# A searched order for the middle of a hybrid attention and retention layer, one weight matrix asked for in steps, and one gate product moved

### Which function is being tuned?

```python
    h = rmsnorm(x, norm_g) @ w_in
    qa, ka, va, za, qb, kb, vb, zb, ga, gb = jnp.split(h, _split_points(), axis=-1)
    ...
    oa = (rmsnorm(oa, subln_g) * (1.0 - lam_init)).reshape(B, T, W_A) * jax.nn.silu(za)
    ob = rmsnorm(ob).reshape(B, T, W_B) * jax.nn.silu(zb)
    m = ga * (oa @ w_oa) + gb * (ob @ w_ob)
    return x + m @ w_out
```

```python
    s = jnp.where(allowed[None, None, None], s, -jnp.inf)
    p = jax.nn.softmax(s, axis=-1)
    a = p[:, :, 0] - lam * p[:, :, 1]
    return jnp.einsum('bhqk,bkhe->bqhe', a.astype(v.dtype), v)
```

```python
    s = jnp.einsum('bnthd,bnshd->bnhts', qc, kc) * d_intra
    intra = jnp.einsum('bnhts,bnshe->bnthe', s, vc)
    u = jnp.einsum('bnshd,bnshe,hs->nbhde', kc, vc, zeta)
    ...
    cross = jnp.einsum('bnthd,nbhde,ht->bnthe', qc, r_before, xi)
    o = (intra + cross).reshape(B, T, H_B, DV_B)
```

### Which lines change?

Three things. The order of the middle no longer comes from one pass: after each group of two steps up to 40 partial orders (courses) are kept, each extended by 0 to 3 filling products at three places of the group, with or without a gate product first; a course carries its own modelled clocks of five engines, and those with the least modelled waste of TensorE stay. The four pieces of the retention gate's weights (rz) are asked for one by one, behind the products rk of block 0, rq of heads 0 and 2 of block 0, and rv of block 0, no longer all behind the last projection. TensorE computes the first gate product, of block 14, ahead of the last two transposes of the projections (qtr, ktr); the other engines' order there is as before. The diff, cut; the old planning code that goes is left out.

```diff
-HOP_US = 0.1
-TURN_US = 0.2
-AHEAD_US = 8.0
-ROOT_US = 3.8
-LATER_US = 1.0
-TURN_DMA_US = 1.5
-TURN_LANDS_US = 2.5
+LATER_US = 0.6
+AHEAD_US = 9.0
+FIRST_TURN_US = 5.0
+KEPT = 40
+FILLS = [(a, b, c) for a in range(4) for b in range(2) for c in range(3) if a + b + c <= 3]
+
...
+    SEM = 0.2
+    ON_PE = {"act": 0.25, "dve": 0.24}
+    PE_US = {"za": 1.73, "rk": 1.73, "rv": 1.73, "rz": 1.73, "rq": 0.875, "rs": 0.224, "ru": 0.224, "ro": 0.455, "sf": 0.0}
+    HALF_US = {"rq": 0.25, "za": 1.06, "rk": 1.06, "rv": 1.06, "rz": 1.06}
+    EXP_US = {3: 0.782, 2: 0.569, 1: 0.36, 4: 1.0}
+    ROOT_US = 3.45
...
+    def pe(self, us, by_rows, *inputs):
+        t = max((self.now["pe"],) + inputs)
+        if by_rows != self.by_rows:
+            t += 0.095
+            self.by_rows = by_rows
+        self.now["pe"] = t + us
+        return t + us + 0.1
...
+    def values(self, step, pt, last):
+        u, j = step
+        us = 0.23 if u[0] == "s" else 0.115 * self.blocks(u, j)
+        inputs = [self.at("exp", u, j), self.at("vc", u)]
+        if j == Plan.unit_steps(u)[0]:
+            inputs.append(self.at("sums"))
+        self.made["pv", u, j] = t = self.pe(us, False, *inputs)
+        self.useful += us
+        if last and u[0] == "s" and u[1] < 7:
+            self.made["vc", ("s", u[1] + 1)] = self.on("pool", 1.28, t) + 6.0
...
+    def rk(self, b, bk):
+        t = self.pe(self.fill_us(("rk", b)), False, self.at("bank", bk))
+        t = self.on("dve", 0.6, t, self.at("ru_mm", b - 1))
+        self.made["bank", bk] = t + self.ON_PE["dve"]
+        self.made["kbT", b] = self.turn(2.6 if b else FIRST_TURN_US, t + 0.3, self.at("rs_mm", b - 1))
+        if b == 0:
+            self.on("pool", 0.63)
...
+    def rs(self, b, bk):
+        t = self.pe(0.224, False, self.at("bank", bk), self.at("kbT", b), self.at("qbT", (b + 1) // 2, 3))
+        self.made["rs_mm", b] = t
+        self.made["bank", bk] = self.made["sd", b] = self.on("dve", 0.6, t, self.at("ro_mm", b - 1)) + self.ON_PE["dve"]
...
+    def waste(self):
+        return self.clocks.now["pe"] - self.filled - self.clocks.useful
...
+    def settle(self):
+        while self.later:
+            item = min(self.later, key=self.ready)
+            if self.ready(item) + LATER_US > max(self.clocks.now["pe"], self.clocks.now["dve"]):
+                return
+            self.emit(item)
...
+        self.step(*f, 6 + self.nfill % 2)
+        self.nfill += 1
+        if f[0] == "rz":
+            self.later += (("gated_b", f[1]),)
+        if f[0] == "za" and not self.gates:
+            self.step("load_gates0")
+        if f in Plan.BEFORE_RZ:
+            self.step("load_rz", f)
+        if f in Plan.EARLY_GATE:
+            self.step("load_gate1", Plan.EARLY_GATE.index(f))
+        self.filled += Clocks.fill_us(f)
...
+    def put_next(self, base, gate_first, share):
+
+        self.settle()
+        if self.floats and self.clocks.at("sums") + 4.0 < self.clocks.now["pe"]:
+            f = self.floats[0]
+            self.floats = self.floats[1:]
+            self.put(f)
+        if self.gates and (gate_first or self.gates[0][0] <= share or self.base >= len(base)):
+            self.put_gates([self.gates[0][1]])
+        elif self.base < len(base):
+            self.base += 1
+            self.put(base[self.base - 1])
+        else:
+            return False
+        return True
...
+        self.add("za_front", TILES[5][0], 7)
...
+    BEFORE_RZ = (("rk", 0), ("rq", 0, 0), ("rq", 0, 2), ("rv", 0))
...
+        whole_fill = sum(map(Clocks.fill_us, base + [("za", b) for _, b in gates]))
+        groups = [seq[n:n + 2] for n in range(0, len(seq), 2)]
+        first = Course(tuple(sorted(gates)))
+        first.nfill = 1
+        first.put_gates(TILES[seq[0][0][1]])
+
+        def score(course, k):
+            course.step("scores", *[(s, (2 * k + i) % 2, (2 * k + i) % 3) for i, s in enumerate(groups[k])])
+
+        score(first, 0)
+        kept = [first]
+        for k, group in enumerate(groups):
+            tried = []
+            for course in kept:
+                for before, between, inside in FILLS:
+                    for gate_first in (False, True):
+                        if gate_first and (before + between + inside == 0 or not course.gates
+                                           or course.gates[0][0] > course.stepped / whole + 0.25):
+                            continue
+                        new = course.copy()
+                        if self.pass_group(new, groups, k, base, (before, between, inside), gate_first, whole, score):
+                            ahead = new.filled - whole_fill * new.stepped / whole
+                            if k <= 3 or k == len(groups) - 1 or -4.0 <= ahead <= AHEAD_US:
+                                tried.append(new)
+            tried.sort(key=Course.waste)
+            kept, like = [], {}
+            for course in tried:
+                key = (course.base, len(course.gates))
+                like[key] = like.get(key, 0) + 1
+                if like[key] <= 3 and len(kept) < KEPT:
+                    kept.append(course)
+        for course in kept:
+            while course.put_next(base, False, 1.0):
+                pass
+        best = min(kept, key=lambda course: course.clocks.now["pe"])
+        self.steps += best.steps()
+        for i, (fb, t) in enumerate(self.gate_order()[:2]):
+            best.tail = None
+            best.settle()
+            self.steps += best.steps()
+            self.add("gate_in", fb, t, i)
+            best.clocks.now["pe"] += 3.4
+        best.tail = None
+        while best.later:
+            best.emit(min(best.later, key=best.ready))
+        self.steps += best.steps()
...
+    def pass_group(self, course, groups, k, base, fills, gate_first, whole, score):
+
+        before, between, inside = fills
+        group = groups[k]
+        share = course.stepped / whole
+        for ahead, what in ((3, "turn_keys"), (0, "load_keys")):
+            for u, j in groups[k + ahead] if k + ahead < len(groups) else ():
+                if u[0] == "s" and u[1] < 8 and j == 0:
+                    course.step(what, u[1])
+        for u, j in group:
+            if u[0] == "p" and j == self.unit_steps(u)[-1]:
+                course.put_gates(TILES[u[1]])
+        for n in range(before):
+            if not course.put_next(base, gate_first and n == 0, share):
                 return False
+        course.settle()
+        if k + 1 < len(groups):
+            score(course, k + 1)
+        for n in range(between):
+            if not course.put_next(base, gate_first and before == 0, share):
                 return False
+        for i, (u, j) in enumerate(group):
+            if i:
+                for n in range(inside):
+                    if not course.put_next(base, gate_first and before + between + n == 0, share):
+                        return False
+                course.settle()
+            course.stepped += self.step_cost(u, j)
+            last = j == self.unit_steps(u)[-1]
+            course.step("values", (u, j), (2 * k + i) % 3, last)
+            if last:
+                if u[0] == "p":
+                    course.settle_a()
+                    course.order_a += (u,)
+                course.step("finish", u)
+                if u[0] == "p":
+                    course.later += (("squares", u),)
+                elif u[1] == 8:
+                    course.floats += (("sf", 0),)
+        return True
...
         def za(b, bk):
+            if b != TILES[5][0]:
+                za_front(b, bk)
+
+        def za_front(b, bk):
...
-                while pieces:
+                while pieces[0][0] != "rz":
...
+        def load_rz(f):
+            e.wait_ge(*at(f[0] + "_mm", *f[1:]))
+            load_piece()
```

More of the change, by code:

```diff
@@ L138, with __init__, copy, fill_us @@
 FIRST_PIECE = 2
-HOP_US = 0.1
-TURN_US = 0.2
-AHEAD_US = 8.0
-ROOT_US = 3.8
-LATER_US = 1.0
-TURN_DMA_US = 1.5
-TURN_LANDS_US = 2.5
+LATER_US = 0.6
[3 more added lines that the diff above has]
+FILLS = [(a, b, c) for a in range(4) for b in range(2) for c in range(3) if a + b + c <= 3]
+class Clocks:
+    SEM = 0.2
[4 more added lines that the diff above has]
+    ROOT_US = 3.45
+    def __init__(self):
+        self.now = {"pe": 0.0, "act": 0.0, "dve": 0.0, "pool": 0.0, "sp": 0.0}
+        self.made = {}
+        self.by_rows = False
+        self.useful = 0.0
+        self.exps, self.normed, self.gated = (), (), ()
+    def copy(self):
+        other = Clocks.__new__(Clocks)
+        other.now, other.made = dict(self.now), dict(self.made)
+        other.by_rows, other.useful = self.by_rows, self.useful
+        other.exps, other.normed, other.gated = self.exps, self.normed, self.gated
+        return other
+    @staticmethod
+    def fill_us(f):
+        if f[1] == 0 and f[0] in Clocks.HALF_US:
+            return Clocks.HALF_US[f[0]]
+        return Clocks.PE_US[f[0]]
+    def at(self, *key):
+        return self.made.get(key, 0.0)
```

(250 more changed lines are left out.)

24 lines of the change are left out of this document (3 added, 21 removed).

### What does the profiler show before the change?

How to read it: one execution, slowest core, us unless ns; L and a number is a source line. 1 busy time by engine, 2 the same in 40 slices (tenths; PEclk the granted TensorE clock), 3 DMA queues, 4 the chain that set the end, 5 groups by cost and what they waited for, 6 DMA issues and landing times.

```text
span 708.2 us, 16479 instructions; the slowest of 8 cores (701.1 to 708.2 us)
## 1 busy us (share of the span) xinstructions
PE 654.2 (92%) x5110; PEld 368.7 (52%) x5110; DVE 331.4 (47%) x945; ACT 366.9 (52%) x726; POOL 223.1 (32%) x588
## 2 busy tenths in 40 slices
PE   3879999869998998899899988999999999999997
PEld 1344555346565655556555555654444545666643
DVE  2585877414454454545545675564222233322244
ACT  3375666456777766768667776762222201233200
POOL 2064445601433414234322254344322201222210
PEclk9999999998999999999999999999999999999999
DMA  8957997693748647535650425244950089400024
GB/s 167 163 144 200 216 229 177 139 141 58 109 54 86 85 65 90 67 69 65 89 79 16 88 40 74 50 72 100 166 105 0 1 264 263 143 1 1 1 105 148
DMA packets 85335, 73.15 MB, mean 103 GB/s; under 512 B 63297, under 2 KB 65473, under 8 KB 84610
## 3 DMA queue, kind: packets, MB, share of 16 engines
q0 software_dynamic: 23568, 25.33, 26.9%
q1 hardware_dynamic: 61682, 46.77, 26.4%
HBM read 68.77 MB, written 17.83 MB: 122 GB/s over the span
## 4 chain that ended last, share of the span: by engine, by line
PE 72%; ACT 7%; issue 7%; DVE 6%; DMA 4%; POOL 3%; SPq 0%; DVEq 0%; POOLq 0%; ACTq 0%
PE psall L788 13%; PE psall L816 8%; PE psall L1011 8%; PE psall L1035 8%; PE psall L1017 8%; PE psall L1047 8%; PE psall L918 7%; PE psall L878 4%; ACT TMP L1154 3%; PE psall L947 2%; DMA TMP<-TMP 2%; PE psall L860 1%; DMA v_p<-TMP 1%; DVE TMP L1480 1%; PE psall L804 1%
## 5 line engine op out<-in xcount | busy, mean ns | idle before, releaser
L1154 ACT ACTIVATE TMP<-psall,consts 128x768 bf16<-128x768 f32 (+2 forms) x204 | 159.4, 829 | 43.3 <-PE psall L878 24.9
L1542 DVE SCALAR_TENSOR_TENSOR TMP<-TMP,psall 128x512 f32<-128x512 f32 (+2 forms) x80 | 47.3, 594 | 111.3 <-PE psall L1035 58.1
L816 PE MATMUL psall<-WA,XNT 128*128 128x512 bf16 (+1 forms) x432 | 94.0, 385 | 5.2 <-DVE XNT L1286 4.4
L788 PE MATMUL psall<-WB,XNT 128*128 128x512 bf16 (+1 forms) x432 | 96.0, 374 | 0.4 <-DVE TMP L1379 0.3
L1766 POOL TENSOR_TENSOR KVQ<-TMP 128x512 bf16<-128x512 f32 (+2 forms) x40 | 43.5, 1090 | 141.8 <-DVE TMP L1542 141.8
L918 PE MATMUL psall<-KVQ,TMP 128*128 128x129 bf16 x1088 | 82.4, 222 | 6.2 <-DVE TMP L1480 4.7
L1220 ACT ACTIVATE TMP<-psall,consts 128x512 f32<-128x512 f32 (+2 forms) x40 | 24.5, 613 | 116.5 <-PE psall L1011 86.9
L918 PEld LDWEIGHTS psall<-KVQ,TMP 128*128 128x128 bf16 x1088 | 64.9, 99 | 24.7 <-issue 23.3
L816 PEld LDWEIGHTS psall<-WA,XNT 128*128 128x128 bf16 (+1 forms) x432 | 40.1, 104 | 49.6 <-issue 10.3
L878 PE MATMUL psall<-KVQ 64*128 64x384 bf16 (+2 forms) x408 | 53.6, 312 | 8.4 <-ACT TMP L1154 6.7
L788 PEld LDWEIGHTS psall<-WB,XNT 128*128 128x128 bf16 (+1 forms) x432 | 38.6, 101 | 37.4 <-issue 4.2
(11 more groups left out here) (157 smaller groups left out, 990.4 us busy)
## 6 DMA issues: line engine op xcount, KB each, us to landing
OAB<-x_p SPq DMA_DIRECT2D x15, 512.0 KB, 9.2
y_p<-KVQ SPq DMA_DIRECT2D x24, 256.0 KB, 2.7
WB<-w_in POOLq DMA_DIRECT2D x20, 256.0 KB, 8.0
KVQ<-x_p SPq DMA_DIRECT2D x9, 512.0 KB, 5.4
k_p<-TMP SPq DMA_DIRECT2D x16, 256.0 KB, 3.6
v_p<-TMP SPq DMA_DIRECT2D x16, 256.0 KB, 6.4
WA<-ck POOLq DMA_DIRECT2D x8, 512.0 KB, 6.3
WA<-cv POOLq DMA_DIRECT2D x8, 512.0 KB, 8.1
```

What stands on the lines that cost most here:

```text
L788: ins = e.matmul(dst, lhsT=XNT[:, kc_, c0:c0 + nt], rhs=Wt[:, kc_, cols], start=(kc_ == 0), stop=(kc_ == 7))
L816: ins = e.matmul(dst, lhsT=XNT[:, c, c0:c0 + nt], rhs=Wt[:, c, cols], start=(c == 0), stop=(c == 7))
L1154: ins = e.activation(out=p[:, 0:768].rearrange("p (c n) -> p c n", c=2)[:, :, c0:nq], in_=two[:, :, c0:nq], func=AF.Exp, bias=btab[:, col: ...
L1542: e.scalar_tensor_tensor(out=u[i][:, 0:n], in0=th[i][:, 0:n], scalar=1.0, in1=banks[4 * half + 2 + m][:, 0:n], op0=ALU.add, op1=ALU.mult). ...
```

### What were the times without the change?

| what | us |
|---|---|
| time, median of 3 runs | 708.91 |
| profiled execution, its own time | 709.78 |
| its span on the slowest core (core 6) | 708.2 |
| TensorE busy, whole span | 654.2 |
| ScalarE / VectorE / GpSimd busy, whole span | 366.9 / 331.4 / 223.1 |
| the middle, 133 to 475.6 us | 342.60 |
| TensorE busy in the middle | 312.34 |
| granted TensorE clock, 133 to 160 us | 0.87 |
| granted TensorE clock, 160 to 200 us / 200 to 250 us | 0.96 / 1.00 |
| DMA share, 133 to 160 us | 1.05 |

### What happened to the run time?

About level: a run takes 0.42% less time than it did.

The changed kernel takes 706.95 us (median of 17 runs) against 709.85 us for the kernel before in the same comparison; the ratio is 0.9958 with a 95% interval of 0.9945 to 0.9971. It is faster, by about 3 us and not by the 9 that were forecast.

What follows compares the result with a forecast made beforehand. TensorE was taken to bound the kernel; gate product 2.5, turned keys 3, clock 1.5 and searched order 2 us made 708.9 - 9 = about 700 us, range 691 to 708, with chance 0.82 for faster.

Steps and rivals of the forecast that it cites:

- 3 us of the wait for the turned keys: At the first retention scores: asking for weights in steps shortens the 4.99 us wait for turned keys by 3 us.
- 1.5 us of clock: TensorE's clock, granted at 0.87 from 133 to 160 us: 1.5 us counted as gain with the stepped weights.
- the same bytes still meet the turn: At the first turned keys' transpose: stepped weights shorten only what is queued ahead of it; 3 of 4.99 us counted.
- fills the 2.1 us before the transposes: Last two projection transposes: first gate product ahead fills their idle time, starts its tanh sooner, frees a bank earlier; 2.5 us.
- The searched order was to bring 2 us: Middle, 133 to 475.6 us: order chosen from a model with finer durations recovers 2 of some 22 us of short waits.
- the model allows these keys 5.0 us: First turn: the slower case, chance 0.10, has keys, weights or cached values landing later than modelled, ending at 713 us.
- a chosen order leans on the model's errors: Middle: the reason given for counting no more than 2 of the 22 us for the searched order.

### Why was the prediction wrong?

It had the direction, and its range, 691 to 708 us, just held the time of 707; but it forecast 9 us where 3 came.

**The main cause of the gain is the stepped weights.** Put alone into the kernel before, they take the mean core span from 704.9 to 702.8 us, 2.1 of the 3.05 us that the whole change gains; taken out of the changed kernel, they cost 1.6 us, and the two other parts without them bring 1.4. The mechanism was the one forecast: the first retention scores wait for keys that a DMA turns, and that transfer meets weight pieces and cached keys and values. With four of the pieces asked for one by one, TensorE's mean wait for these keys fell from 4.15 to 1.59 us in the order of the kernel before. With all of those held back until it had landed, it took 3.6 us instead of 9.8. The Trainium skill, in "DMA: Bandwidth & Descriptors", section "Issuing engines are not separate DMA queues", says that transfers started by different engines run on the same 16 DMA engines and interleave. The trace agrees: the turn, asked for by SyncE, took 9.8 us with GpSimd's loads beside it and 3.6 us without them.

**The size of this step was wrong.** For the stepped weights the forecast counted 3 us of the wait for the turned keys and 1.5 us of clock, 4.5 in all; 1.6 to 2.1 came. The prediction itself said that the same bytes still meet the turn, and then counted as if most of them were gone. In the changed kernel the DMA share from 133 to 160 us is 0.99, and the turn still takes 9.8 us of the 11.8 on the slowest core; the mean wait fell by 0.7 us, from 4.15 to 3.43, and not by the 2.6 us that the steps alone took from it. Nor can the bytes simply be put behind: with the turn ahead of all loads its wait went to zero, and a wait of 5.79 us for the retention gate's weights took the gain away (703.2 against 701.8 us).

**The first gate product "fills the 2.1 us before the transposes": that is the step that failed outright.** TensorE computes this product ahead of the last two transposes of the projections, where it had stood idle, and 2.5 us were counted for it; put back into its old place, it left the mean core span at 701.9 against 701.8 us. The product writes PSUM bank 7, and bank 7 holds the last block's key projection until VectorE has normalised it. That is the same VectorE work the transposes had waited for: in the kernel before they waited 1.08 us for the queries' half of it and then 1.02 us for GpSimd's copy of the keys' half. The moved product waits 1.78 us for the keys' half. The idle time was there, but the product could not start in it. With the product in bank 0, which nothing held, the wait was gone, the first retention key product came 1.9 us sooner, and the mean core span fell to 698.7 ± 0.5 us, 3.1 us under the changed kernel. So a gain of the size forecast comes in a kernel with one other bank number, and the diff showed the number: the plan hands out banks 2, 3, 4, 5 and 7 in turn to the projections, and the last key projection's is 7.

**The searched order was to bring 2 us; with the other two parts the spans show nothing of it** (701.7 ± 0.3 us with the order of the kernel before, 701.8 ± 0.2 with the searched one). In the waits that it was made for the 2 us are there: from the first retention scores to the first merge-gate product TensorE waits 19.2 us in the mean of eight cores with the old order and 17.1 with the new, as the waits for VectorE, the sums' copies above all, fell from 8.3 to 2.7 us and those for ScalarE's exponentials rose from 9.3 to 12.3. What the forecast left out is what the order does to the first turned keys: their mean wait is 2.45 us with the old order and 3.43 with the new. The new order puts two of the products that the weight pieces follow ahead of the turn, the old one only one, so one more piece of 256 KB is asked for before the keys are; no run changed that by itself. And the model allows these keys 5.0 us where they take 9.8, so the searched order too puts their scores where TensorE must wait. The forecast's caution was right, that a chosen order leans on the model's errors, but 2 us were still too many for the whole.

**The clock.** The forecast counted its 1.5 us with the turn. On the slowest core the first full product behind the wait for the turned keys took 3.10 us before and 1.96 after. A second place shows it too. In the kernel before, the stretch from the last value projection to the first retention key product took 11.66 us on three cores, with a granted clock of 1.00 in it, and 12.67 to 13.34 us on five, with 0.87; in the changed kernel it takes 11.9 us on each, at 1.00, so its mean fell by 0.6 us. From 133 to 160 us the granted clock was 0.85 to 0.94 on the eight cores before and is 0.88 to 1.00 after. How much of the 3 us the clock is in all was not measured by itself.

**What stays open.** The parts don't add up. On top of the stepped weights (702.8), the searched order without the moved product gives 701.9, the moved product without the searched order 701.7, and both together 701.8 us. Each brings about 1 us, with an error of 0.3 to 0.4, if it is the only one added, and nothing as the second. The longer wait for the turned keys under the searched order is likely a part of it; one profiled execution of each kernel doesn't settle the rest.

### What carries over to other kernels?

Before work is moved into an idle stretch, look up what holds each thing it needs, its output bank too: here a product could not start in the idle time because its bank waited for the same engine as the work it was put ahead of, and another bank number was worth about as much as the whole change (3.1 ± 0.5 against 3.05 us). Putting off loads beside a late transfer shortens that transfer only by the bytes that really no longer meet it, and the deadline of what is put off must be read from the trace, since the wait can come back there, larger. A plan searched on a model improves what the model prices; check the waits of every engine and of every transfer after it, as some of the gain may be paid for elsewhere: here 2 us less waiting in the middle came with 1 us more at its first turned keys.

### What was not expected of the hardware?

The same DMA transpose of the first block's keys took 3.6 us with no load asked for beside it and 8.2 to 11.8 us on the slowest cores of the kernels that load weights and cached keys and values beside it. And TensorE's clock made cores that run the same program differ within some ten microseconds: with the gate product in its old place, the stretch from the last value projection to the first retention key product took 11.66 us on a core whose granted clock in that stretch was 1.00, and 13.27 us on one where it was 0.87, with the same two waits of 1.08 and 1.02 us at the transposes.
